# The sample tokens' recurrence in the trunk phase: 29 stages between the products in place of four steps of the recurrence phase

**Trace summary.** One profiled execution on the slowest core, in us unless ns is written; L12 is line 12 of the kernel. 1 busy time (PEld: TensorE's weight loads), 2 busy tenths in 40 slices (PEclk: granted clock), 3 DMA queues, 4 the chain that ended last, 5 costly groups with the idle time before them and its releaser, 6 DMA issues. The chain is left out here.

```text
span 4281.4 us, 78073 instructions
## 1 busy us (share of the span) xinstructions
PE 3991.8 (93%) x31933; PEld 2600.9 (61%) x31933; DVE 1686.6 (39%) x3119; ACT 1207.8 (28%) x2601; POOL 355.5 (8%) x555
## 2 busy tenths in 40 slices
PE   8999999999799997999968988877899999999999
PEld 4555555556466665666657877766455555555774
DVE  4531000037566665566657877765111111111111
ACT  4330000025455553555534444443000000000000
POOL 1000000000000001654210111011000000000000
PEclk9999999999899998999979999998899999999999
DMA  3102211113511201221111111111332312222221
GB/s 109 35 25 71 93 48 62 60 54 109 138 31 31 60 26 42 54 58 48 42 40 40 37 42 37 33 21 23 114 91 52 101 62 52 52 85 74 72 69 35
DMA packets 330488, 248.96 MB, mean 58 GB/s; under 512 B 95123, under 2 KB 301257, under 8 KB 323991
## 3 DMA queue, kind: packets, MB, share of 16 engines
q1 hardware_dynamic: 309878, 198.60, 16.8%
q0 software_dynamic: 15504, 43.79, 3.1%
q10 hardware_dynamic: 4752, 1.57, 0.2%
HBM read 178.40 MB, written 65.49 MB: 57 GB/s over the span
## 5 line engine op out<-in xcount | busy, mean ns | idle before, releaser
L242 PE MATMUL z_acc<-hT,z_wt 128*128 128x424 f32 (+1 forms) x2320 | 828.1, 519 | 0.0
L2542 PE MATMUL m_gp<-hT,m_wg 128*128 128x384 f32 (+1 forms) x2304 | 708.2, 461 | 16.1 <-DMA m_wg<-in_w_oa 16.1
L242 PEld LDWEIGHTS z_acc<-hT,z_wt 128*128 128x128 f32 x2320 | 441.4, 191 | 379.6 <-issue 379.6
L2542 PEld LDWEIGHTS m_gp<-hT,m_wg 128*128 128x128 f32 x2304 | 429.2, 191 | 272.7 <-DMA m_wg<-in_w_oa 16.3
L2584 ACT ACTIVATE m_sg<-m_gp 128x384 f32<-128x384 f32 (+1 forms) x144 | 66.7, 463 | 1127.6 <-PE m_gp L2542 1127.6
L2549 PE MATMUL m_op<-m_o,m_wg 128*128 128x384 f32 (+1 forms) x1152 | 364.3, 459 | 0.0
L921 PE MATMUL a_S<-a_kh,a_qh 96*128 96x512 f32 (+3 forms) x640 | 290.4, 538 | 12.9 <-DMA a_kh<-kT 12.9
L2549 PEld LDWEIGHTS m_op<-m_o,m_wg 128*128 128x128 f32 x1152 | 214.3, 190 | 127.2
L1322 PE MATMUL s_kn<-s_wuk,s_ckT 128*128 128x512 f32 x528 | 282.7, 617 | 0.0
L2597 DVE SCALAR_TENSOR_TENSOR m_sg<-m_sg,m_op 128x384 f32<-128x384 f32 x96 | 50.0, 521 | 590.5 <-PE m_op L2549 590.5
L1036 DVE TENSOR_REDUCE a_mx<-a_S 128x1 f32<-128x512 f32 (+3 forms) x320 | 192.4, 607 | 118.9 <-PE a_S L921 72.9
(11 more groups left out here) (420 smaller groups left out, 5604.1 us busy)
## 6 DMA issues: line engine op xcount, KB each, us to landing
m_wg<-in_w_in SPq DMA_DIRECT2D x72, 512.0 KB, 4.0
zT<-z_st SPq DMA_DIRECT2D x21, 1056.5 KB, 6.1
s_ck<-in_cache_ckv SPq DMA_DIRECT2D x256, 64.0 KB, 1.8
z_wt<-in_w_in SPq DMA_DIRECT2D x29, 512.0 KB, 4.3
r_raw<-zT SPq DMA_DIRECT2D x48, 256.5 KB, 3.1
m_xb<-in_x_prompt POOLq DMA_DIRECT2D x16, 512.0 KB, 4.7
out_y_p<-m_yb POOLq DMA_DIRECT2D x16, 512.0 KB, 3.0
qT<-p_qkT SPq DMA_DIRECT2D x16, 384.0 KB, 3.3
```

What stands on the lines that cost most here:

```text
L242: last = nc.tensor.matmul(acc[c][:, 0:tn], wt[:, u, k], hT[:, k, t0:t0 + tn], start=(k == 0), stop=(k == KD - 1))
L2542: last = mm(gp[i % 2][:, 0:tn], wg[:, w % NWT, q], hT[:, q, t0:t0 + tn], start=(q == 0), stop=(q == KD - 1))
```

**Old kernel.**

| | us |
|---|---|
| median of 3 runs | 4278.06 |
| profiled execution | 4283.1 |
| its span, first to last instruction | 4281.4 |
| tensor engine busy | 3991.8 (93%) |
| VectorE busy | 1686.6 (39%) |
| ScalarE busy | 1207.8 (28%) |
| GpSimd busy | 355.5 (8%) |

**Reference program.**

```
xs = s + (s_prev - s) * rw_mu                    # s_prev: the token before, or state_rwkv_shift
r, k, v, wd, ad = split(xs)
w = -softplus(-(w0 + tanh(wd) @ w2)) - 0.5;  decay = exp(-exp(w));  a = sigmoid(a0 + ad @ a2)
kk = k * rw_kk, normalised per head;  k = k * (1 + (a - 1) * rw_ka)
for each token:  sa = S @ kk
                 S  = S * decay - outer(sa, kk * a) + outer(v, k);   o = S @ r
y = group_norm(o) * gn_g + gn_b + sum(r * k * rw_rk) * v
o_b = y * silu(b_g);   outputs: o_b (into the merge) and the last S of each sequence
```

**Modification.** The sample items 16 to 19 leave `rwkv_phase`: `at(n)` knows 0 to 15 only, and `schedule` runs n from -1 to 17. The code for sample items stays there, unused.

In `trunk_phase` a function `recurrence(i, c)` is called on the tensor engine behind `product(i, c)`, and on VectorE and ScalarE behind their copy of chunk c of tile i. It runs the whole sample recurrence once for all four pairs of heads: two columns of 128 tokens (two pairs of heads each), 64 tokens per chunk, with masks that keep the eight sequences apart. The sample columns are taken from the trunk's banks by one more copy in `copy_out` (`sx`, `bg8`), not read back from `zT`. The buffers are those that the RG-LRU part has left (`xa`, `xc`, `ag`, `tg`, `tr`, `ti`, `av`, `mv`, `uv`, `wri`), the banks are the three `gate` banks. GpSimd's queue issues 22 loads of parameters, tables and states behind the last `oaT` store, and five stores at the end. The sequence of stages on the tensor engine is

- (15,1) parameters and previous tokens transposed; (16,1), (16,3), (17,1), (17,3) the states turned, 16 matmuls of 64x64 each
- (21,2) sum of squares; (21,3) low-rank products; (22,4) bonus sum; (23,0) six transposes; (23,1) 64 products of the old states with 16 columns each; (23,2) and (23,3) tokens with tokens; (23,4) two transposes and one group
- (24,1) to (25,0) the inverse, groups of 8 to 16 matmuls; (25,1) outputs; (25,3) and (26,0) mean and variance
- (25,4), (26,1), (26,3), (27,0) the new states, four matmuls each, 512 columns wide; (27,1), (27,2), (27,3), (28,0) the states turned back

Two small transposes move: the copy of `ends_r` from behind tile 21 to behind tile 11, the transpose of `sh` from behind tile 21 to behind its chunk 1. The trunk phase has 52 semaphores more.

```diff
             def at(n):
-                return None if not 0 <= n <= 19 else (n, n // 4, n % 2, n // 2, n % 4) if n < 16 else (n, n - 16, n % 2, n // 2, None)
+                return (n, n // 4, n % 2, n // 2, n % 4) if 0 <= n < 16 else None
...
-            for n in range(-1, 22):
+            for n in range(-1, 18):
                 run(n)
...
+                def diagonal(bank, lhs, rhs):
+                    for e in range(2):
+                        for b in range(2):
+                            for cc in range(2):
+                                k = (2 * e + b) * HD
+                                last = mm(bank[HALF[cc], k:k + HD], lhs[HALF[cc], e, b], rhs[HALF[cc], e, b], start=True, stop=True)
+                    return last
+                def turn_states(bank, src, q):
+                    for b in range(DB):
+                        for e in range(2):
+                            last = mm(bank[HALF[e], b * HD:(b + 1) * HD], src[HALF[e], q, b], ident[HALF[e], HALF[e]], start=True, stop=True)
+                    return last
+                def new_states(bank, q):
+                    b, cc = q // 2, q % 2
+                    for e in range(2):
+                        mm(bank[HALF[e]], TM8[HALF[cc], e, b, 1], Vm8[HALF[cc], e, b].rearrange("p b c -> p (b c)"), start=True, stop=False)
+                        last = mm(bank[HALF[e]], TM8[HALF[cc], e, b, 0], Um8[HALF[cc], e, b].rearrange("p b c -> p (b c)"), start=False, stop=True)
+                    return last
...
+                    if (i, c) == (23, 1):
+                        pe.wait_ge(bon_r8, 1)
+                        ws = gate[0][:].rearrange("p (q a t) -> p q a t", q=4, a=2)
+                        for q in range(4):
+                            for b in range(DB):
+                                for e in range(2):
+                                    t0 = (q % 2) * NS + b * TS
+                                    last = mm(ws[HALF[e], q, :, b * TS:(b + 1) * TS], S8[HALF[e], q, b], AR8[HALF[e], q // 2, :, t0:t0 + TS],
+                                              start=True, stop=True)
+                        last.then_inc(ws_pe, 1)
...
+                    if (i, c) == (24, 1):
+                        pe.wait_ge(x_r8, 1)
+                        diagonal(gate[1], GM8[:, :, :, 0], X8).then_inc(right_pe, 1)
...
+                    if (i, c) == (26, 1):
+                        new_states(gate[2], 1).then_inc(st_pe8, 1)
...
                 for i, (kind, n, col) in enumerate(tiles):
                     if i >= 2:
                         for c in range(5):
                             product(i, c)
+                            if i == LAST_SHIFT and c == 1:
+                                pe.wait_ge(freed[4], LAST_SHIFT)
+                                pe.wait_ge(s_in, 4)
+                                tr_(gate[1][0:(DB + 1) * NSH, 0:P], sh[:].rearrange("p a n -> p (a n)"), ident[:]).then_inc(sh_t, 1)
+                            recurrence(i, c)
...
+                    if (i, c) == (22, 4):
+                        blocks = lambda t: t.rearrange("p (b t) -> p b t", b=2)
+                        v.wait_ge(exp_r8, 1)
+                        tt(AR8[:, :, 1], blocks(xr8), blocks(ec8), ALU.mult)
+                        tt(AR8[:, :, 0], blocks(kk8), blocks(ecx8), ALU.mult)
+                        tt(Bn8, rn8, enc8, ALU.mult)
+                        tt(Kt8, kf8, enc8, ALU.mult).then_inc(ar_r, 1)
...
+                        if c == 4 and n <= LR:
+                            op(sx[:, n - 8, :, 1:], acc[c][:, T - t0:tn].rearrange("p (b t) -> p b t", b=DB))
...
+                g.wait_ge(res_r, 1)
+                g.dma_start(obT[:, :, T:TT].rearrange("q p t -> p q t"), heads(res8)).then_inc(s_out, 16)
+                for q in range(4):
+                    g.wait_ge(so_r, q + 1)
+                    g.dma_start(O["s_S"][0, :, 2 * q:2 * q + 2].rearrange("b e i j -> (e i) b j"), So8[:, q]).then_inc(s_out, 16)
```

More of the change, by code:

```diff
@@ L122, in load, with trunk_phase @@
             eng.dma_start(dst, src).then_inc(self.loaded, 16)
-def trunk_phase(nc, A, O, hT, ident, zT, oaT, pw):
+def trunk_phase(nc, A, O, hT, ident, zT, oaT, obT, pw):
     with Phase(nc, "z") as p:
@@ L140, in trunk_phase @@
         gate = [p.ps(f"gate{i}", [P, W]) for i in range(3)]
[L141 removed]
+        rows_all = p.sb("rows", [P, 512])
+        rows = rows_all[0:NR]
         K = p.sb("K", [P, 4, NR])
@@ L162, in trunk_phase @@
         sh_t, sh_cp, sh_out = p.sem("sht"), p.sem("shc"), p.sem("sho")
+        NQ = 4 * NS
+        HALF = [slice(0, HD), slice(HD, P)]
+        LR = 20
+        part = lambda t, k, n=NQ: t[:, k * NQ:k * NQ + n]
+        heads = lambda t: t.rearrange("p (q t) -> p q t", q=4)
+        sx = xa[:, 0:13 * DB * (TS + 1)].rearrange("p (n b t) -> p n b t", n=13, b=DB)
+        o8, gs8, sr8, res8 = (xa[:, 936 + k * NQ:936 + (k + 1) * NQ] for k in range(4))
+        xs8, dd8, ga8, lw8 = part(xc, 0, 3 * NQ), part(xc, 3, 3 * NQ), part(xc, 6), part(xc, 7)
@@ new lines, in trunk_phase @@
+        xr8, xk8, xv8 = (part(xc, k) for k in range(3))
+        cc8, cx8, ec8, enc8, ecx8, kk8, rn8, kf8 = (part(ag, k) for k in range(8))
+        rkk8, sq8, Bn8, Kt8, bon8, rt8 = (part(tg, k) for k in (0, 1, 4, 5, 6, 7))
+        AR8 = part(tg, 2, 2 * NQ).rearrange("p (b a t) -> p b a t", b=2, a=2)
+        GM8 = part(tr, 0, 4 * NQ).rearrange("p (e b k c) -> p e b k c", e=2, b=2, k=4)
+        TM8 = part(tr, 4, 3 * NQ).rearrange("p (e b k c) -> p e b k c", e=2, b=2, k=3)
+        w8 = part(tr, 7)
@@ new lines, in trunk_phase @@
+        wri_flat = wri[:].rearrange("p n k c -> p (n k c)")
+        X8, Xt8, Y8, AH8 = (part(wri_flat, k).rearrange("p (e b c) -> p e b c", e=2, b=2) for k in range(4))
+        by_batch = lambda t: t[:, 0:8 * NQ].rearrange("p (q b c) -> p q b c", q=4, b=DB)
+        by_token = lambda t: t[:, 0:8 * NQ].rearrange("p (e k b c) -> p e k b c", e=2, k=2, b=DB)
+        S0n, S8, So8 = by_batch(uv), by_batch(av), by_batch(mv)
+        Vm8, Um8 = by_token(ti), by_token(uv)
+        lora8, masks8, scan8 = mv[:, 0:512], mv[:, 512:768], mv[:, 1152:1408]
@@ L260, in _ @@
                         product(*piece)
+                mm, tr_ = nc.tensor.matmul, nc.tensor.transpose
+                def diagonal(bank, lhs, rhs):
[5 more added lines that the diff above has]
+                    return last
@@ L2658, in build @@
             pw = PrepWeights(nc, inner)
-            trunk_phase(nc, A, O, hT, ident, zT, oaT, pw)
+            trunk_phase(nc, A, O, hT, ident, zT, oaT, obT, pw)
             prep_phase(nc, A, O, hT, ident, zT, qT, kT, v_d, wa_d, pw)
```

348 lines of the change are left out of this document (337 added, 11 removed).

**Forecast.** The tensor engine was taken to bound the kernel. Recurrence phase -162 us and trunk +40 gave -122 from the profiled 4283.1, 4161, and 4156 as median; own range 4146 to 4168, with bounds 4136 to 4182.

**Outcome.** The edit saved 2.8% of the run time.

| | before | after |
|---|---|---|
| median, us | 4278.02 (4 runs, 4276.4 to 4283.35) | 4156.86 (4 runs, 4153.61 to 4164.51) |
| ratio, 95% interval | 1 | 0.9717 (0.97 to 0.9734) |
| profiled execution, us (span) | 4283.1 (4281.4) | 4164.51 (4162.8) |

The forecast was 4156 us. The profiled execution of after lies 7.7 us above its median, that of before 5.1 above its own, so the traces account for 118.6 us of span where the medians differ by 121.2.

A forecast was written before the change was run, and what follows sets the result against it.

The forecast's parts named there:

- What bounds the kernel: Whole kernel: the tensor engine, busy 93% of the span; in the trunk's last 21 tiles 579.12 of 580.00 us.
- Trunk, 38.7 us: Trunk: 29 added stages cost their full tensor-engine time, 38.7 us with matmuls, state updates and tile-size changes.
- (c): Rival, trunk: small stages overlap and state updates run side by side, 28 us in the trunk, 4144 in all; 15%.
- Exit, 1 us: Trunk's exit: clearing 52 more semaphores costs 0 to 3 us, taken as 1.
- Covers: Trunk: each stage stands one chunk (5.7 us) or more behind the VectorE or ScalarE result it waits for, hiding it.
- Step 15, 40 to 32 us: Recurrence phase, last prompt item: losing the next item's inputs, a wait and half the low-clock loss takes off 8 us.
- Tail, 31.9 to 26 us: Recurrence phase, last two steps: shorter chain links and fewer transposes, less 1.9 us for wider outputs; bounds 24 and 30.
- (a): Rival, trunk: low-column stages drop the clock and slow the next products, +20 us, 4176; 13%.
- (b): Rival, recurrence phase: step 15 and the tail don't shrink, bound by their chain of levels, +15 us, 4171; 10%.
- (d): Rival, trunk: the low clock stays from tile 15 on, 14 tiles double, +392 us, 4548; 2%.
- (e): Rival, trunk: a stage waits a whole tile for its producer, 28 us for each such place; 2%.

The follow-up runs named there:

- both: Changed kernel with the 20 recurrence items of before, so the sample tokens are computed twice: 4308.32 us, ratio 1.0068 to before.
- short_only: Changed kernel without the trunk's stages and their loads, so the sample tokens' RWKV branch is not computed: 4119.96 us, ratio 0.9629 to before.
- new_states_half: Changed kernel with only the even heads' output half in each state-update stage, two matmuls instead of four: 4164.74 us in one execution.
- switches: Changed kernel with unused small matmul groups, 64x64 or full-tile, added behind the products of trunk tiles 9 to 13: 4170.43 us in one execution.
- one_chunk_earlier: Changed kernel with every stage run one chunk earlier on the tensor engine alone: 4185.6 us, ratio 0.9783 to before.
- turn_full: Changed kernel with states turned by four 128x128 transposes per pair of heads instead of 16 small matmuls, and more DMAs: 4149.57 us in one execution.
- best: Changed kernel with full-transpose state turns, roots before the gate in the last step, and the 16-column stage cut in two: 4143.55 us, ratio 0.9695 to before.
- tail_order: Changed kernel with ScalarE computing the roots before the gate in the recurrence phase's last step: 4152.72 us in one execution.

**Why the prediction was right.**

The time was right to 1 us, and that is partly luck: the trunk with its exit came out 5 us cheaper and the recurrence phase 4 us worse than forecast, and the two cancel. By its own steps:

- **What bounds the kernel.** Right. The tensor engine had no wait in tiles 8 to 28, so each stage was a full cost, and `both` and `short_only` show that the two sides add.
- **Trunk, 38.7 us.** Measured 34.8, in after and in `both`. Two terms were mis-sized, with opposite signs (-4.6 and, in the other 25 stages, +2.7); some 2 us more lie in small pieces of 0.1 to 0.4 us. The state updates were taken as 12.8 us with their change of tile size and took 8.2 (their four stages in after, with the 0.36 us each): the prediction held that in program order only the middle two of four matmuls can overlap, and both halves ran side by side from the start (`new_states_half`). Rival (c) had that part right. The change of tile size was taken as 0.2 us a stage, 5.8 in all, and is 0.36 for 64-wide stages, 0.14 for others (`switches`), 9.1 in all; the row at 2784.16 shows one way, of 0.1 us, and the way back, which no row of before shows, is dearer. The rate of 0.03 an instruction, the largest term, was right (0.029), and so was its use for the 16-column matmuls (3.95 for 4.04).
- **Exit, 1 us.** 0.35.
- **Covers.** None missing; one chunk of distance is what holds them (`one_chunk_earlier`).
- **Step 15, 40 to 32 us.** It is 34.3. The low clock after the column sums did go here (the window's clock is 1.00), though in `turn_full` and `best` it is 0.95 and the step takes 37.1 us. What stayed is a wait like that of 1.12 us in front of 2818.52, which the prediction had put down to VectorE's 3.4 us for the next item's inputs. Timelines of before and of after, what stands in front of the wait in each, and after's wait:

```profile
2817.01 0.39 PE L2018 MATMUL r_SO<-r_GT 64*64 64x64 f32 x6
...
2852.52 0.40 PE L2445 MATMUL r_G<-r_GT,r_GU 64*64 64x128 f32 x3
2854.34 0.98 PE L2445 MATMUL r_G<-r_GT,r_GU 64*64 64x128 f32 x27 [1.42 <-issue]
```

  The inputs are gone, and there is a wait of 1.42 us at the end of the step. In both kernels it stands in the middle of a group: ten of the 64 instructions of L2018 have run when it begins in before (the row shows the last six), three of the 32 of L2445 in after. These are loops of matmuls with no wait for a semaphore in them, so no result of another engine can be what the engine waited for. What it is stays open. That is more than half of the 2.3 us missed.
- **Tail, 31.9 to 26 us.** It is 27.7. The chain links went as forecast (2859.03 to 2859.94, 0.91 for 0.92). Missing was what is late next: with the sample item gone, the last output belongs to a prompt block, and its tanh waits for a buffer whose store was just issued. Before, the last gate had no wait in this place, and its reciprocal came 3.2 us behind the sums. `tail_order` gives 2.5 us of it back.
- **Rivals.** (a) The mechanism exists: two and four times the thin products lose 4.7 and 10.6 us more than their work. The changed kernel has one such stage, and its price in seven profiles was five times nothing and twice 1.7 us, not 20. (b) Right in a small part: step 15 and the tail shrank by 10.4 us of 14 forecast, so their chain of levels wasn't what bound them in the main. (c) Right for the state updates only; its 28 us for the trunk were too few. (d) and (e) didn't occur.

So -157.9 for the phase instead of -162, and +35.2 for the trunk and its exit instead of +40: two misses of 4 and 5 us with opposite signs. Besides, the profiled execution had 6 us of scatter in unchanged phases and 1.9 us less behind the phase. With scatter of this size between executions, a forecast right to 1 us says no more than one right to 5.

**What to carry to other kernels.**

Work moved into a stretch that one engine bounds costs its full time on that engine; count its instructions from a row of the same tile size, and add a price for each change between tile sizes and back, which came out the same for groups of two, eight and sixteen matmuls. Keep each stage one whole unit of other work behind what it waits for, and check by moving it one unit nearer whether that distance is needed. Where a last item is removed, look at which buffer the new last item waits for: the order that suits a full pipeline isn't the one that suits its end.

**What the runs showed of the hardware.**

- 64x64 matmuls of 512 columns into the other output half (the same bank, other partitions) start ahead of one that stands before them in the program, and cost nothing: a stage takes 1.86 us with half of them, 1.87 with all.
- Going from 128-wide products to 64-wide tiles and back takes 0.36 us, with 4, 16 or 32 instructions of 64 columns between; to another full-tile group and back 0.14.
- During a stage of matmuls with 16 columns, one directly behind the other, the granted clock fell from 1.00 to 0.50 with the engine busy all the time, where the stage was repeated two or four times; behind the single stage of 3.9 us the next product was slow in two profiles of seven. Four full transposes in place of 32 small instructions saved 0.84 us.
- Waits that the profile puts down to "issue" on the tensor engine, 1.1 to 1.4 us at the end of a recurrence step, stood in the middle of loops of matmuls that wait for no other engine. That VectorE was working beside them was no evidence that they waited for it.
